# Per-expert loops, slot release and the place of the combine in a mixture-of-experts kernel

## The chip, the cores and the metric

One Trainium2 chip, one core of it. The time is the device time of one execution in microseconds (us), the median of the runs taken; lower is better.

## The reference

One layer of a hybrid encoder over 256 tokens of width 1024, all in float32: a token mixer (attention with a window and a gated linear recurrence), then a mixture of experts. The change touches only the second part and what prepares it:

```python
def moe_ffn(hid, w_router, b_router, w_up, b_up, w_down, b_down):
    logits = (t @ w_router + b_router)            # t: 256 x 1024, 32 experts
    top_logit, top_e = lax.top_k(logits, TOP_K)   # TOP_K = 4
    gate = jax.nn.softmax(top_logit, axis=-1)
    ...
        hu = t_pad[tok] @ w_up[e] + b_up[e]       # 1024 x 2048
        x_glu = jnp.minimum(hu[:, 0::2], SWIGLU_LIMIT)
        x_lin = jnp.clip(hu[:, 1::2], -SWIGLU_LIMIT, SWIGLU_LIMIT)
        act = x_glu * jax.nn.sigmoid(SWIGLU_ALPHA * x_glu) * (x_lin + 1.0)
        return act @ w_down[e] + b_down[e]        # 1024 x 1024
    ...
    y = jax.ops.segment_sum(rows * w_rows[:, None], row_token, num_segments=N + 1)[:N]
```

`y` is then normed, gated and added to the residual.

## The kernel before

Each engine has its own instruction stream, written out by hand, and the streams meet in semaphores. The first part (the mixer) runs to about 350 us, the routing to 371 us; `tab_ready` then starts the expert stage.

**Experts and items.** The router's choice is sorted on the chip. An expert's tokens are cut into items of at most CAP = 32 tokens, and the table `tab` holds, for each place p in the order of work, the number of its first item. With these inputs there are 53 items: by place 3, 1, 1, 1, 2, 1, 1, 2, 1, 4, 1, 1, 2, 1, 5, 1, 1, 2, 1, 1, 2, 1, 3, 1, 1, 2, 1, 4, 1, 1, 2, 1 (counted in the timeline of TensorE). Places are numbered from 0 below.

**Weights.** An expert has 12 pieces of 1 MB: eight of the up matrix (j = 0 to 7) and four of the down matrix (j = 8 to 11). They pass through a ring of 20 slots; piece j of place p lies in slot (12p + j) mod 20. SyncE issues the loads in order (line 410), each behind a wait on the semaphore `slot_used[k]` of its slot (line 399). TensorE increments that semaphore only in the code for the last item of an expert. Place 0's pieces are loaded before the stage begins.

**TensorE** (lines 1020 to 1037) runs through 32 places, written out one after the other, since the slot numbers are constants. A place has its code twice: a loop over all items but the last, behind an If that is skipped where there is one item, and separate code for the last item. The steps of one item:

- `up` (line 956): four bias matmuls (line 960) of `bsel`, which GpSimd's `pick_bias` makes for each item, then 64 matmul instructions (line 967, two for each float32 matmul) over the eight up pieces. After the fourth piece it gathers the next item's tokens (`gather`, line 923); at the end it transposes them (`turn_gathered`, line 931).
- VectorE's `activate` (line 1345) and ScalarE's `sigmoid` (line 641) turn the result `hu` into `act_sb`. TensorE transposes it (`turn_act`, line 981) and ScalarE copies it to `actT` (line 656), or to `act_kept` for the later items of an expert (line 663).
- `down` (line 984): 64 matmul instructions (line 992) over the four down pieces, then the transposition of the gated one-hot matrix (line 1004).
- `combine` (line 936, matmuls on line 943): adds the item's rows, which ScalarE copies on line 647, to the sum `y_ps`, with the matrix that VectorE copies on line 1369. For the last item of an expert it stands behind the next expert's ups, between `turn_gathered` and `turn_act`; for the others right behind their `down`.
- `end_of` (line 1012) loads the next bound from `tab` into a register. It stands between that `combine` and `turn_act`.

`biases` (lines 947 to 954) writes gate times b_down into `y_ps` ahead of all items, at 372.80 us.

## Time and profile before

| | |
|---|---|
| median of 3 runs | 1399.47 us (1393.51 to 1401.44) |
| the profiled execution's own time | 1398.27 us |
| its span in the profile | 1395.9 us |
| TensorE busy with matmuls | 1146.5 us (82%) |
| VectorE / ScalarE busy | 327.3 us (23%) / 318.5 us (23%) |
| HBM read | 465.76 MB |
| expert stage | about 371 to 1386 us |

The expert stage reads 372 pieces of 1 MB. The rows further down come from five views: busy time and DMA share by stretches, DMA queues and issues, TensorE's timeline in order of time, the chain of work that ended last, and all instructions of one source line. "idle before <- releaser" says how long the engine stood still and what ended it; "issue" means that nothing in the profile held it.

### The profile page before, as it was taken

What the parts mean: (1) busy time and instruction counts of PE and PEld (TensorE: products, weight loads), DVE (VectorE), ACT (ScalarE), POOL (GpSimd) and SP (SyncE); (2) the same over time, 40 slices, a digit from 0 to 9 for tenths busy, and PEclk for the clock granted to TensorE, in tenths of its full rate; (3) what the DMA queues carried; (4) which work ended last, traced back from release to release, by engine and by line L of the source; (5) the groups of instructions that cost most, each with busy time, mean ns of one, the idle gap of its engine ahead of it and who ended that gap; (6) DMA issues with size and microseconds to landing.
All of it is one profiled execution on the core that took longest, in us unless ns stands there. A gap on an engine that the chain in (4) does not pass through costs nothing.

```text
span 1395.9 us, 26581 instructions
## 1 busy us (share of the span) xinstructions
PE 1146.5 (82%) x10619; PEld 575.0 (41%) x10619; DVE 327.3 (23%) x831; ACT 318.5 (23%) x614; POOL 49.1 (4%) x130
## 2 busy tenths in 40 slices
PE   2999999997788778586887978988678787868886
PEld 1788777773433323132343423433122332314333
DVE  2134336834321111011111212112011211212112
ACT  1117974201111112111112211221112111111212
POOL 4000000013000000000000000000000000000000
PEclk9999999999599999988999989999889999999998
DMA  9745453773469999999889996699999999998995
GB/s 314 278 149 213 151 212 137 263 293 125 172 247 405 417 417 416 415 415 417 359 330 417 415 418 266 262 415 416 416 417 416 416 415 416 416 418 346 370 416 241
DMA packets 96094, 469.66 MB, mean 336 GB/s; under 512 B 8495, under 2 KB 9753, under 8 KB 60105
## 3 DMA queue, kind: packets, MB, share of 16 engines
q1 hardware_dynamic: 93584, 465.60, 83.0%
q8 instruction: 100, 1.64, 0.5%
q10 hardware_dynamic: 2024, 1.72, 0.4%
q0 software_dynamic: 368, 0.57, 0.2%
q14 instruction: 18, 0.14, 0.0%
HBM read 465.76 MB, written 2.10 MB: 335 GB/s over the span
## 4 chain that ended last, share of the span: by engine, by line
PE 49%; SPq 27%; DMA 11%; DVE 7%; issue 4%; ACT 1%; ACTq 0%; POOLq 0%; POOL 0%; DVEq 0%
SPq L410 27%; PE gate_ps L967 14%; PE y_ps L749 10%; DMA store<-in_w_up_dram 9%; PE bank L992 8%; PE y_ps L829 3%; PE y_ps L861 2%; PE bank L923 2%; DMA b_router_b<-in_b_router_dram 1%; PE y_ps L943 1%; PE gate_ps L981 1%; DVE mod_add L1353 1%; DVE mod_add L1356 1%; DVE mod_add L1349 1%; PE gate_ps L960 1%
## 5 line engine op out<-in xcount | busy, mean ns | idle before, releaser
L967 PE MATMUL gate_ps<-store,mod_add 128*32 128x512 f32 x3392 | 438.1, 642 | 81.6 <-DMA store<-in_w_up_dram 70.9
L967 PEld LDWEIGHTS gate_ps<-store,mod_add 128*32 128x32 f32 x3392 | 108.8, 115 | 334.2 <-issue 186.2
L992 PE MATMUL bank<-store,mod_add 128*32 128x256 f32 x3392 | 204.4, 385 | 28.6 <-issue 11.7
L992 PEld LDWEIGHTS bank<-store,mod_add 128*32 128x32 f32 x3392 | 112.6, 111 | 108.9 <-issue 26.9
L749 PE MATMUL y_ps<-store 128*128 128x256 f32 x656 | 149.4, 385 | 1.9 <-ACT store L526 1.0
L1349 DVE TENSOR_SCALAR mod_add<-gate_ps 128x256 f32<-128x256 f32 x53 | 22.5, 425 | 522.4 <-PE gate_ps L967 522.4
L749 PEld LDWEIGHTS y_ps<-store 128*128 128x128 f32 x656 | 124.1, 192 | 27.0 <-issue 9.3
L639 ACT ACTIVATE pT<-bank 128x256 f32<-128x256 f32 x54 | 20.7, 383 | 282.8 <-PE bank L923 282.8
L1369 DVE COPY kz<-gate_ps 128x256 f32<-128x256 f32 x53 | 22.5, 425 | 249.5 <-PE gate_ps L1004 249.5
L647 ACT ACTIVATE pT<-bank 128x256 f32<-128x256 f32 x53 | 20.3, 383 | 243.2 <-PE bank L992 243.2
L943 PE MATMUL y_ps<-pT,kz 32*128 32x256 f32 x848 | 62.0, 404 | 13.4 <-DVE kz L1369 13.4
L923 PE MATMUL bank<-page_g,sc 128*32 128x256 f32 x864 | 63.7, 401 | 5.7 <-issue 4.2
L643 ACT ACTIVATE mod_add<-mod_add 128x256 f32<-128x256 f32 x53 | 22.1, 417 | 196.3 <-DVE mod_add L1349 196.3
L981 PE MATMUL gate_ps<-ident,mod_add 128*128 128x128 f32 x106 | 23.7, 307 | 47.2 <-DVE mod_add L1356 47.2
L923 PEld LDWEIGHTS bank<-page_g,sc 128*32 128x32 f32 x864 | 29.0, 116 | 55.4 <-issue 45.0
L639 ACT ACT_TABLE_LOAD x32 | 41.1, 1283 | 44.7 <-issue 44.7
L943 PEld LDWEIGHTS y_ps<-pT,kz 32*128 32x128 f32 x848 | 40.1, 186 | 24.3 <-ACT pT L647 18.0
L478 POOL CAST sc<-item_sel 96x32 bf16 (+1 forms) x54 | 11.1, 206 | 1035.0 <-PE gate_ps L967 993.9
L643 ACT ACT_TABLE_LOAD x32 | 41.1, 1283 | 0.6
L981 PEld LDWEIGHTS gate_ps<-ident,mod_add 128*128 128x128 f32 x106 | 11.0, 146 | 64.9 <-issue 34.7
L1338 DVE TENSOR_TENSOR sc<-kz,pos_item 128x64 f32<-128x64 f32 x107 | 23.4, 219 | 51.1 <-issue 51.0
L960 PE MATMUL gate_ps<-mod_mul,sc 96*32 96x512 bf16 x212 | 22.5, 414 | 14.4 <-issue 13.7
(308 smaller groups left out, 908.1 us busy)
## 6 DMA issues: line engine op xcount, KB each, us to landing
store<-in_w_up_dram SPq DMA_DIRECT2D x256, 1024.0 KB, 20.7
store<-in_w_down_dram SPq DMA_DIRECT2D x128, 1024.0 KB, 23.8
store<-in_w_ada_dram SPq DMA_DIRECT2D x12, 2048.0 KB, 9.6
store<-in_w_in_dram SPq DMA_DIRECT2D x10, 2048.0 KB, 8.8
store<-in_w_br_attn_dram SPq DMA_DIRECT2D x2, 2048.0 KB, 9.5
store<-in_w_br_lru_dram SPq DMA_DIRECT2D x2, 2048.0 KB, 11.8
store<-in_w_mix_out_dram SPq DMA_DIRECT2D x2, 2048.0 KB, 8.4
store<-in_x_dram SPq DMA_DIRECT2D x1, 1024.0 KB, 5.6
```

What stands on the lines that cost most here:

```text
L410: sp.dma_start(dst, src).then_inc(w_slot[k], 16)
L639: a.activation(xg_tok, bank[7][:, 0:256], ACT.Copy).then_inc(xg_copied, 1)
L643: a.activation(sig, glu, ACT.Sigmoid, scale=ALPHA).then_inc(sig_ready, 1)
L749: ins = pe.matmul(proj[t % 2], w[:, k, :], uT[:, k, :], start=(k == 0), stop=(k == KT - 1))
L829: ins = pe.matmul(proj[q % 2], w[:, k, :], src[:, k, :], start=(k == 0), stop=(k == KT - 1))
L923: ins = pe.matmul(gathered[32 * c:32 * c + 32, :], oh[:, h, :], u2[:, h, 256 * c:256 * c + 256], start=(h == 0), stop=(h == TH - 1), tile_ ...
L943: ins = pe.matmul(y_ps[:, r, 256 * h:256 * h + 256], ohgT[part, P * h:P * h + P], rows[part, :], start=False, stop=False, skip_group_check ...
L960: pe.matmul(hu[32 * c:32 * c + 32, :], bsel[:, :], b_up_parts[:, 512 * c:512 * c + 512], start=True, stop=False, skip_group_check=True, ti ...
L967: ins = pe.matmul(hu[32 * c:32 * c + 32, :], xgT[:, k % 2, k // 2, :], ring[:, at, 512 * c:512 * c + 512], start=False, stop=(k == KT - 1) ...
L981: ins = pe.transpose(act_turned[:, P * b:P * b + P], act_sb[:, P * b:P * b + P], ident[:, :])
L992: ins = pe.matmul(dn[32 * r:32 * r + 32, 0:256], actT[:, P * b + 32 * q:P * b + 32 * q + 32], ring[:, at, D * b + 256 * r:D * b + 256 * r ...
L1349: v.tensor_scalar(glu, bank[4][:, 0:512:2], LIMIT, None, ALU.min).then_inc(glu_ready, 1)
```

## The change

- TensorE's place becomes two loops over its items, each run at least once: the first does `up`, `gather`, `turn_gathered`, `turn_act`; the second `combine` of the item before, `down`, and the transposition (now `turn_hot`). The code for the last item and the Ifs go. `gather` moves from the middle of `up` to behind it. `combine` always stands ahead of `down`.
- `slot_used` has one semaphore for each of the 12 pieces, incremented by every item. SyncE waits until it has reached the count of items up to the end of the expert that held the slot, a register value from `tab`. `up_done` and `down_done` are two of these semaphores.
- GpSimd makes `bsel` once per expert.
- `y_ps` is started with four matmuls of zeros (`zero_y`); `biases` moves to place 1, behind its first loop. For it VectorE copies `gateT` to other partitions, and b_down's load goes behind the copies of the spread vectors. The first `combine` adds zeros, for which GpSimd writes three tiles.
- ScalarE takes `sigmoid` ahead of `copy_gathered`; `copy_rows` has one more wait (`comb_done`). VectorE's `activate` and `gated_hot` each have one loop instead of a first item and an If.

```diff
@@ SyncE @@
+            items_then = None
             for p in range(1, E):
+                items_before, items_then = items_then, sp.value_load(tab[0:1, p:p + 1], min_val=1, max_val=ITEMS - 2)
                 e = sp.value_load(tab[0:1, p + T_ID:p + T_ID + 1], min_val=1, max_val=E - 1)
                 for j in range(PER):
                     k, used = slot_of(p, j)
                     if used:
-                        sp.wait_ge(slot_used[k], used)
+                        held_by, held_as = divmod(PER * p + j - SLOTS, PER)
+                        sp.wait_ge(slot_used[held_as], items_then if held_by == p - 1 else items_before)
...
-            sp.wait_ge(slot_used[x1_slot], x1_uses + 1)
+            sp.wait_ge(slot_used[KT + 2], items_then)
@@ GpSimd @@
+            g.memset(rows, 0.0).then_inc(rows_ready, 1)
+            g.memset(ohgT, 0.0).then_inc(ohgT_ready, 1)
+            g.memset(zero, 0.0).then_inc(zero_ready, 1)
...
-            with g.Fori(0, n_items) as i:
-                g.wait_ge(up_done, i + 1)
-                pick_bias(i + 1).then_inc(bsel_ready, 1)
+            with g.Fori(1, E) as p:
+                first = g.value_load(tab[0:1, bass.ds(p, 1)], min_val=1, max_val=ITEMS - 2)
+                g.wait_ge(up_done, first)
+                pick_bias(first).then_inc(bsel_ready, 1)
@@ ScalarE @@
             def copy_rows(i):
                 a.wait_ge(down_done, i + 1)
+                a.wait_ge(comb_done, i + 1)
...
+                sigmoid(first)
                 copy_gathered(first + 1)
-                sigmoid(first)
@@ TensorE @@
+            def zero_y():
+                pe.wait_ge(zero_ready, 1)
+                for r in range(4):
+                    pe.matmul(y_ps[:, r, :], zero[0:1, 0:P], zero[0:1, :], start=True, stop=False, skip_group_check=True)
...
-                pe.wait_ge(rows_ready, i + 1)
-                pe.wait_ge(ohgT_ready, i + 1)
+                pe.wait_ge(rows_ready, i + 2)
+                pe.wait_ge(ohgT_ready, i + 2)
...
             def biases():
+                pe.wait_ge(gateT_ready, 1)
+                pe.wait_ge(b_down_in, 16)
...
+                ins.then_inc(y_biased, 1)
+                pe.wait_ge(y_biased, 1)
...
-                pe.wait_ge(bsel_ready, i + 1)
+                pe.wait_ge(bsel_ready, p + 1)
...
-                    if k == KT - 1:
-                        ins.then_inc(up_done, 1)
-                    elif last:
-                        ins.then_inc(slot_used[at], 1)
-                    if k == 3:
-                        gather(i + 1)
-                turn_gathered(i + 1, slot_used[at] if last else None)
+                    ins.then_inc(slot_used[k], 1)
...
             gather(0)
-            biases()
+            zero_y()
             turn_gathered(0)
             first, end = 0, end_of(0)
             pe.wait_ge(b_up_ready, 1)
             for p in range(E):
-                with pe.If(first + 1 < end):
-                    with pe.Fori(first, end - 1) as i:
-                        up(i, p, False)
-                        if p:
-                            pe.wait_ge(ohgT_ready, first)
-                        turn_act(i)
-                up(end - 1, p, True)
-                if p:
-                    combine(first - 1)
+                with pe.Fori(first, end) as i:
+                    up(i, p)
+                    gather(i + 1)
+                    turn_gathered(i + 1)
+                    pe.wait_ge(ohgT_ready, first + 1)
+                    turn_act(i)
                 following = end_of(p + 1) if p < E - 1 else None
-                turn_act(end - 1)
-                with pe.If(first + 1 < end):
-                    with pe.Fori(first, end - 1) as i:
-                        down(i, end, p, False)
-                        combine(i)
-                down(end - 1, end, p, True)
+                if p == 1:
+                    biases()
+                with pe.Fori(first, end) as i:
+                    combine(i - 1).then_inc(comb_done, 1)
+                    down(i, p)
+                    pe.wait_ge(act_stored, end)
+                    turn_hot(i)
                 first, end = end, following
@@ VectorE @@
+            v.tensor_copy(gateT_y, gateT).then_inc(gateT_ready, 1)
...
-                activate(first)
-                with v.If(first + 1 < end):
-                    with v.Fori(first + 1, end) as i:
-                        activate(i)
-                gated_hot(first)
-                with v.If(first + 1 < end):
-                    with v.Fori(first + 1, end) as i:
-                        gated_hot(i)
+                with v.Fori(first, end) as i:
+                    activate(i)
+                with v.Fori(first, end) as i:
+                    gated_hot(i)
```

## Rows read from the trace of the kernel before

**Rows 1.** Busy by stretch: PE, PEld, DVE, ACT, POOL, then clock, DMA share, GB/s.

```profile
390.00:405.00 15.00, 11.92 (x120) 3.90 (x116) 4.15 (x12) 2.07 (x6) 0.41 (x2) 1.00 0.20 84
405.00:680.00 275.00, 216.99 (x2262) 82.03 (x2258) 40.65 (x117) 46.30 (x84) 2.68 (x13) 0.90 1.01 411
...
705.00:712.00 7.00, 6.39 (x111) 3.72 (x112) 1.03 (x3) 0.80 (x2) 0.00 (x0) 1.00 0.21 85
...
845.00:857.00 12.00, 10.41 (x108) 3.31 (x103) 2.07 (x6) 1.18 (x3) 0.21 (x1) 1.00 0.05 21
...
1294.00:1379.00 85.00, 72.08 (x826) 31.19 (x822) 15.65 (x45) 18.87 (x33) 1.03 (x5) 0.96 1.00 407
```

**Rows 2.** DMA issues of the page, with size and median us to landing.

```profile
store<-in_w_up_dram SPq DMA_DIRECT2D x256, 1024.0 KB, 20.7
```

**Rows 3.** TensorE's timeline, start of the expert stage and an inner item of place 0.

```profile
370.94 1.93 PE L923 MATMUL bank<-page_g,sc 128*32 128x256 f32 x16 [1.49 <-DVE sc L1338]
372.80 7.19 PE L951 MATMUL y_ps<-store,mod_mul 32*128 32x256 f32 x16
...
381.12 5.51 PE L967 MATMUL gate_ps<-store,mod_add 128*32 128x512 f32 x32
...
393.31 0.40 PE L960 MATMUL gate_ps<-mod_mul,sc 96*32 96x512 bf16 x4
...
403.69 0.40 PE L960 MATMUL gate_ps<-mod_mul,sc 96*32 96x512 bf16 x4
```

**Rows 4.** The chain that ended last, places 29 and 30: start, us, what.

```profile
1312.01 1.29 issue
...
1317.14 0.86 PE bank L923 x16
1318.00 3.49 PE gate_ps L967 x32
...
1323.32 0.45 PE gate_ps L981 x2
...
1323.79 0.39 ACT mod_add L656
...
1324.85 4.56 issue
1329.41 5.82 PE bank L992 x60
```

**Rows 5.** ScalarE's and VectorE's timeline behind an item's ups in place 0.

```profile
411.89 0.42 DVE L1349 TENSOR_SCALAR mod_add<-gate_ps 128x256 f32<-128x256 f32 x1 [8.16 <-PE gate_ps L967]
412.35 0.42 ACT L643 ACTIVATE mod_add<-mod_add 128x256 f32<-128x256 f32 x1 [3.51 <-DVE mod_add L1349]
```

**Rows 6.** TensorE's timeline, second loop of place 9, and an item at the low clock.

```profile
698.17 1.15 PE L943 MATMUL y_ps<-pT,kz 32*128 32x256 f32 x16 [0.61 <-DVE kz L1369]
...
659.78 6.12 PE L967 MATMUL gate_ps<-store,mod_add 128*32 128x512 f32 x32
```

**Rows 7.** TensorE's sequencer by line: ns min/median/max (load of a bound, branches).

```profile
L1012 PEldq TENSOR_LOAD <-cols x32: 302/308/486, 373.4 to 1354.4; - x32
L1021 PEldq COMPARE_BRANCH  x32: 70/274/4267, 374.3 to 1364.4; - x32
L1022 PEldq COMPARE_BRANCH  x21: 76/76/244, 392.9 to 1345.7; - x21
L1033 PEldq COMPARE_BRANCH  x21: 64/69/228, 418.9 to 1361.2; - x21
```

**Rows 8.** DMA queues from 371 to 1396 us: packets, MB, share of 16 engines.

```profile
q8 instruction: 88, 1.44, 0.6%
```

**Rows 9.** The last weight load on SyncE's queue, and TensorE's last downs.

```profile
L410 SPq DMA_DIRECT2D store<-in_w_down_dram x1: 4166/4166/4166, 1354.5 to 1354.5; - x1
DMA to landing us min/median/max: 24.6/24.6/24.6
...
1378.84 3.66 PE L992 MATMUL bank<-store,mod_add 128*32 128x256 f32 x64 [0.47 <-ACT mod_add L656]
```

More of the change, by code:

```diff
@@ L148, in hybrid_block @@
         w_router_sb = of_x(KT, E)
-        b_down_sb = of_x(D, rows=E)
         lg, gt, eq, eq_n, mask, gate, posm = (of_x(TH, E) for _ in range(7))
@@ L288, in hybrid_block @@
         w_slot = [sem(f"w_slot{k}") for k in range(SLOTS)]
-        slot_used = [sem(f"slot_used{k}") for k in range(SLOTS)]
-        up_done = sem("up_done")
-        down_done = sem("down_done")
+        slot_used = [sem(f"slot_used{j}") for j in range(PER)]
+        up_done, down_done = slot_used[KT - 1], slot_used[PER - 1]
         oh_ready = sem("oh_ready")
@@ L313, in hybrid_block @@
         x1_back = sem("x1_back")
+        comb_done = sem("comb_done")
+        zero_ready = sem("zero_ready")
+        b_down_in = sem("b_down_in")
+        gateT_ready = sem("gateT_ready")
         y_biased = sem("y_biased")
@@ L615, in _ @@
                      .then_inc(spread_copied, 1)
+            a.wait_ge(mod_vec, 3)
+            a.dma_start(b_down_y, b_down.rearrange("l e d -> (l e) d")).then_inc(b_down_in, 16)
             for h in range(TH):
@@ L659, in _ @@
                     with a.Fori(first + 1, end) as i:
+                        sigmoid(i)
                         copy_gathered(i + 1)
-                        sigmoid(i)
                         a.wait_ge(actT_done, i + 1)
@@ L925, in gather, with turn_gathered @@
                 ins.then_inc(gather_done, 1)
-            def turn_gathered(i, freed=None):
+            def turn_gathered(i):
                 pe.wait_ge(xg_copied, i + 1)
@@ L947, in biases, with up @@
             def biases():
+                pe.wait_ge(gateT_ready, 1)
+                pe.wait_ge(b_down_in, 16)
                 for h in range(TH):
                     for r in range(4):
-                        ins = pe.matmul(y_ps[:, r, 256 * h:256 * h + 256], gateT[:, P * h:P * h + P],
-                                  b_down_sb[:, 256 * r:256 * r + 256], start=(h == 0), stop=False, skip_group_check=True)
-                        if h == TH - 1 and r == 3:
-                            ins.then_inc(y_biased, 1)
-            def up(i, p, last):
-                pe.wait_ge(bsel_ready, i + 1)
+                        ins = pe.matmul(y_ps[:, r, 256 * h:256 * h + 256], gateT_y[:, P * h:P * h + P],
+                                        b_down_y[:, 256 * r:256 * r + 256], start=False, stop=False,
+                                        skip_group_check=True, tile_position=(96, 0))
+                ins.then_inc(y_biased, 1)
+                pe.wait_ge(y_biased, 1)
+            def up(i, p):
+                pe.wait_ge(bsel_ready, p + 1)
                 for c in range(4):
@@ L982, in turn_act, with down @@
                 ins.then_inc(actT_done, 1)
-            def down(i, end, p, last):
+            def down(i, p):
                 pe.wait_ge(actT_ready, i + 1)
@@ L1220, in _ @@
             v.wait_ge(mod_vec, 3)
-            link(v.tensor_copy(gate2_rows[64:P, :], mod_add[64:P, 2, :]))
+            for _, kept, row2 in gate2_rows:
+                link(v.tensor_copy(kept, row2))
             v.wait_ge(proj_evac, T_END - 1)
```

41 lines of the change are left out of this document (13 added, 28 removed).

## The prediction

> **What bounds the kernel now.** TensorE is busy for 82% of the span, but that is an average, so I read the stretches first [rows 1]. From 371 us on the kernel reads 372 pieces of 1 MB; from 405 to 680 us the DMA share is 1.01 at 411 GB/s, and one piece takes 1.0486 MB / 0.414 = 2.53 us, an expert 30.4 us. A place with one item costs TensorE about 15 us (below), so in most places TensorE waits for weights and what it saves there is lost. The DMA engines stand still only where a place has many items and holds its slots: [rows 1] shows 390 to 405 us (place 0, three items; share 0.20), 705 to 712 (place 9, four items) and 845 to 857 (place 14, five items; share 0.05). There are seven such stretches, with 680 to 684, 878 to 889, 1262 to 1266 and 1287 to 1294, some 50 us in all. A load is issued about 20.7 us before it lands [rows 2], eight pieces ahead, so a delay of TensorE shows in the end only when it exceeds some 20 us. So the end is set by turns: by DMA, then by TensorE from the landing of a heavy place's ups to the release of its slots, then by DMA again, and in the last 85 us by both side by side.
>
> **The item's period: `gather`.** An inner item takes 403.69 - 393.31 = 10.38 us [rows 3]. The gather inside `up` is 0.86 us of it [rows 4]. Behind the last up matmul (1318.00 + 3.49 = 1321.49) TensorE must wait for `act_sb` until 1323.32, 1.83 us [rows 4]. The edit puts the gather into that gap. What then has to fit: gather 0.86, its drain about 0.2, ScalarE's copy 0.38, handing over 0.05, two transposes 0.37: 1.86 us. ScalarE must be free for the copy: `sigmoid` now comes first and runs 0.5 to 0.9 us behind the ups (412.35 against VectorE's start at 411.89) [rows 5], before the gather is done, so it does not collide. The gap is filled to the brim and the item saves 0.86 us at the full clock. VectorE's copy of `xgT` (0.42 us) ends some 0.1 us before the next ups want it, behind `turn_act` and the four bias matmuls. Bounds: a saving of 0.86, or nothing where the copy comes late. At the low clock (1.2 GHz in place of 2.4; 32 up matmuls in 6.12 us [rows 6], where a chain row at the full clock has 3.49 [rows 4]) the gather alone takes 1.7 us and the item loses about 1 us. Where the ups wait for DMA, gather and its place cost nothing.
>
> **`combine` and the bound.** Between `turn_act` and `down` TensorE waited only for ScalarE's copy, 1323.79 to 1324.2, 0.47 us [rows 4], and in a place with several items not at all. Now `end_of` and `combine` stand there. The bound's load takes 0.31 us plus 0.17 of register work [rows 7]; it ran in the sequencer under the old `combine`, now it starts with `turn_act` (0.37 us of issue), so with the loop's branch about 0.35 us come through (0 to 0.6). `combine` takes 1.15 us [rows 6]. A single-item place: -0.86 + 0.35 + 1.15 - 0.47 = +0.2 us, nothing. A place with n items: -0.86n + 1.5. In the second loop nothing moves: `combine` still follows the transposition of the item before and waits the same 0.61 us for VectorE [rows 6]. The wait `comb_done` ends before `down` begins; queued behind it are only ScalarE's copies, which need that `down` anyway.
>
> **Heavy places.** The first item's gather was hidden by DMA waits in places 9, 14 and 27, so n - 1 items save. Place 9: -3 x 0.86 + 1.5 = -1.1; its first item ended at the low clock (the 6.12 us row is its successor), which may cost 1, so I take -0.6. Place 14: -4 x 0.86 + 1.5 = -1.9. Place 27: -1.1. Sum -3.6 us; bounds -5 and +5 (no saving at all: 3 x 1.5).
>
> **Start.** `biases` (7.19 us at the low clock) leaves the path ahead of the first ups [rows 3]. In its place: `zero_y`, four 512-column bfloat16 matmuls, by the columns and the low clock about 0.43 us each, 1.7 us, then transposes and copy about 1.1 us. The first ups start near 375.8 in place of 381.12: 5.3 us sooner. But TensorE runs at the low clock there until about 385 (the row of 5.51 us mixes both). If the clock rises at the same moment, half of it counts: 2.65. Three gathers save 2.6, `combine` and load cost 1.5: place 0 releases its last slots 3.7 us sooner, and the stall of 390 to 405 us shrinks by that. Bounds: 1 (clock rises later) to 6.4 (all 5.3 count). `biases` itself comes back in place 1 at 3.6 us full clock, (half of 7.19), behind that place's ups: those have just freed eight slots, 20 us of loads, and SyncE is eight pieces ahead [rows 2], so it is hidden; without that cover it costs 3.6 us. Behind the moved `end_of` and `biases` nothing else of TensorE's queue is due.
>
> **Instructions.** TensorE's code per place is written once, not twice. From 371 us on 88 instruction packets, 1.44 MB, take 0.6% of 1025 us, 6.2 us of all DMA engines [rows 8], 0.07 each, and they share the engines with the weights. 88 / 32 = 2.75 per place; about half go, some 40: -2.8 us (bounds 0, if other engines' code is behind them, and -3.1).
>
> **Tail.** From 1294 to 1379 us DMA and TensorE are both busy [rows 1]. The last piece lands at 1354.5 + 24.6 = 1379.1; TensorE needs it for the last quarter of the downs, at 1378.84 + 2.75 = 1381.6 [rows 9]. TensorE can gain 2.4 us there before DMA holds it. Its stalls without a cause in the profile: 1.29 and 4.56 us, then 5.82 us for downs that take 3.6 [rows 4]; with 0.50 and 1.24 elsewhere, near 10 us. The first of them is the If's branch, which takes 0.27 us in the median and up to 4.27 [rows 7]. The Ifs go, so I expect most of it to go and the 2.4 us cap to hold; taken -2.2, bounds 0 and -2.4.
>
> **Edits at nothing.** `pick_bias` once a place: GpSimd's 0.2 us lay in the gap, one fewer wait. SyncE's register waits release at the same item as before; its extra load of 0.3 us falls where it is 20 us ahead. One ScalarE table load less per place lay beside the ups. The POOL memsets lie in a wait of 77 us, b_down's load behind the spread copies has 90 us to land, VectorE's second row copy (0.42 us) lies ahead of a 5.6 us wait. The last load (`out` back into x1) waits for the third down piece, up to 1.8 us later, with 7 us to spare.
>
> **Sum.** -3.7 - 3.6 - 2.8 - 2.2 = -12.3 us. Against the profiled execution: 1398.3 - 12.3 = 1386.0. The median of the runs lies 1.2 us higher: 1387.2, forecast 1387.
>
> **Rivals.**
> 1. *Gap not hidden.* The copy of the gathered tokens comes late in each item, so `gather` saves nothing and `combine` costs: start 2.65 - 1.5 = -1.2, heavies +4.5, instructions -2.8, tail -2.2: -1.7, 1398 us. For it: a margin of 0.1 us. Against it: each term is from a row.
> 2. *Stalls and packets stay.* Fetching isn't tied to the doubled code; only start and heavy places give: -7.3, 1392 us. For it: some stalls, as the 4.56 us one, lie in straight code.
> 3. *Loops that refetch (slower).* A loop's return misses its code as the If's branch did, at about 2.9 us (between its median and its longest). It decides where DMA waits for TensorE: returns in places 0, 9, 14, 27 and 30 are 2 x (2 + 3 + 4 + 3 + 1) = 26, 75 us: 1398 - 12 + 75, about 1462; at only one return in six it is break-even. Against it: the 42 returns of the old loops, with bodies of the same size, took at most 0.24 us [rows 7].
> 4. *The clock rises sooner and stalls vanish wholly:* start -6.4, heavies -5, -3.1, -2.4: about -17, 1382 us.
>
> The old loops' returns are short here. The Trainium skill (Runtime: NRT & Kernel Launch, Instruction fetch mechanics) says a taken branch whose target isn't in the current page window forces a fetch of it, and that kernels therefore prefer full unrolling. By that rule the skipped If is the dear branch and the short return is not, and the trace agrees, with 4.27 against 0.24 us; were the window left by a return, the rule would give rival 3.
>
> **Chances.** Forecast 0.60, rival 2 0.16, rival 1 0.12, rival 4 0.08, rival 3 0.04. Range: from rival 4's side to rival 1's, 1380 to 1397. What can be told from no change is 0.5%, 7 us, with 1392.5 as the line. Faster: most of the forecast (0.54), 4, and half of 2: 0.70. Same: 0.23. Slower: 0.07, rival 3 and the far side of 1.
>
> **What would show it.** DMA share near 0 in 390 to 405 us for 3.7 us less; the inner item at 9.5 us in place of 10.38; about 48 instruction packets from 371 us on; no branch of TensorE over 1 us; the last piece's landing setting the last downs. Wrong if the gap behind the ups grows beyond 2.1 us, or if `biases` in place 1 leaves the DMA engines idle.

## The result, and the profile after

The changed kernel takes 1378.09 us in the median of four runs (1375.98 to 1379.21), beside 1400.16 us (1393.51 to 1401.44) for the kernel before on the same chip: a ratio of 0.985, 95% interval [0.982, 0.988]. The forecast was 1387, range 1380 to 1397. So the sign is right, but the gain of 22 us is nearly twice the 12.3 us of the sum, and the time lies below the range.

The profiled execution took 1375.98 us, its span is 1374.1 (before: 1398.27 and 1395.9). A row of its DMA queues from 371 us on:

```profile
q8 instruction: 46, 0.75, 0.3%
```

88 instruction packets have become 46 [rows 8]: the forecast said about 48.

Where the time went is read from TensorE's rows at the points where the pace changes hands. A heavy place (0, 9, 14, 27) takes over when the last piece of its up matrix has landed, and gives the pace back to DMA when the downs of its last item begin and free their slots. In the kernel before, these points are the following rows (last downs of place 0; then for places 9, 14 and 27 the ups behind the last landing, and the last downs):

```profile
425.56 3.66 PE L992 MATMUL bank<-store,mod_add 128*32 128x256 f32 x64
654.89 1.93 PE L967 MATMUL gate_ps<-store,mod_add 128*32 128x512 f32 x8 [1.44 <-DMA store<-in_w_up_dram]
710.67 3.66 PE L992 MATMUL bank<-store,mod_add 128*32 128x256 f32 x64
817.86 1.06 PE L967 MATMUL gate_ps<-store,mod_add 128*32 128x512 f32 x8 [1.82 <-DMA store<-in_w_up_dram]
887.97 3.66 PE L992 MATMUL bank<-store,mod_add 128*32 128x256 f32 x64
1240.05 1.07 PE L967 MATMUL gate_ps<-store,mod_add 128*32 128x512 f32 x8 [1.46 <-DMA store<-in_w_up_dram]
1292.21 3.66 PE L992 MATMUL bank<-store,mod_add 128*32 128x256 f32 x64
```

and in the changed kernel, with its last weight load behind them:

```profile
420.81 3.66 PE L1001 MATMUL bank<-store,mod_add 128*32 128x256 f32 x64
648.19 1.07 PE L982 MATMUL gate_ps<-store,mod_add 128*32 128x512 f32 x8 [0.64 <-DMA store<-in_w_up_dram]
699.84 3.66 PE L1001 MATMUL bank<-store,mod_add 128*32 128x256 f32 x64
805.23 1.07 PE L982 MATMUL gate_ps<-store,mod_add 128*32 128x512 f32 x8 [0.65 <-DMA store<-in_w_up_dram]
872.36 3.66 PE L1001 MATMUL bank<-store,mod_add 128*32 128x256 f32 x64
1221.37 1.07 PE L982 MATMUL gate_ps<-store,mod_add 128*32 128x512 f32 x8 [1.43 <-DMA store<-in_w_up_dram]
1273.00 3.66 PE L1001 MATMUL bank<-store,mod_add 128*32 128x256 f32 x64
...
L413 SPq DMA_DIRECT2D store<-in_w_down_dram x1: 4161/4161/4161, 1335.3 to 1335.3; - x1
DMA to landing us min/median/max: 23.2/23.2/23.2
```

The last weight lands at 1379.1 before [rows 9] and at 1335.3 + 23.2 = 1358.5 after. With the start of the first gather as the stage's start (370.94 and 371.19), this gives four parts:

| part | before | after | gained, us |
|---|---|---|---|
| start: first gather to place 0's last downs | 54.6 | 49.6 | 5.0 |
| the four stretches paced by DMA (last downs of 0, 9, 14, 27 to the next landing named) | 775.5 | 767.3 | 8.2 |
| places 9, 14, 27: landing to last downs | 55.8 + 70.1 + 52.2 | 51.7 + 67.1 + 51.6 | 4.1 + 3.0 + 0.5 |
| end: last landing to the end of the span | 16.8 | 15.6 | 1.2 |

These are 22.0 us; the stage began 0.2 us later, which leaves the 21.8 us between the spans. The largest part is the one paced by DMA, 2.0 + 1.8 + 3.1 + 1.4 us in its four stretches. It hardly shows in the mean rate. Stretches of place 9 and of DMA alone before (columns as in [rows 1]):

```profile
640.00:720.00 80.00, 66.62 (x728) 25.57 (x732) 12.44 (x36) 10.73 (x24) 0.82 (x4) 0.91 0.88 354
...
895.00:1210.00 315.00, 250.63 (x2768) 97.40 (x2764) 50.00 (x144) 58.02 (x104) 3.30 (x16) 0.95 1.02 416
```

and of places 9 and 14 and of DMA alone after:

```profile
640.00:720.00 80.00, 70.60 (x826) 30.19 (x830) 16.07 (x44) 10.48 (x26) 0.42 (x2) 0.96 0.93 381
...
790.00:895.00 105.00, 91.93 (x1040) 37.92 (x1044) 19.55 (x54) 13.74 (x32) 0.42 (x2) 0.95 0.82 332
895.00:1210.00 315.00, 251.65 (x2720) 95.41 (x2712) 52.19 (x144) 42.13 (x91) 2.29 (x11) 0.91 1.02 417
```

416 or 417 GB/s, but a piece counts as landed only when all of it is there. How the engines finish shows in the last 2 us ahead of the last landing, before and then after:

```profile
1377.00:1379.00 2.00, 1.11 (x18) 0.47 (x14) 1.73 (x5) 0.48 (x3) 0.00 (x0) 1.00 0.77 307
```

```profile
1356.40:1358.40 2.00, 0.65 (x12) 0.13 (x4) 0.00 (x0) 0.00 (x0) 0.00 (x0) 1.00 1.03 414
```

Before, part of the engines are done while others still carry the last piece (share 0.77); after, all are busy to the end (1.03). The reader should note the clock column too: from 895 to 1210 the mean granted clock fell from 0.95 to 0.91, and nothing was lost, because DMA sets the pace there. In place 9 it rose from 0.91 to 0.96, and there it counts.

TensorE's timeline after, place 0, then the second items of places 9 and 14, and the last downs:

```profile
376.07 9.54 PE L982 MATMUL gate_ps<-store,mod_add 128*32 128x512 f32 x64
...
388.09 0.40 PE L975 MATMUL gate_ps<-mod_mul,sc 96*32 96x512 bf16 x4
...
396.75 0.44 PE L939 MATMUL bank<-ident,pT 128*128 128x128 f32 x2 [0.49 <-ACT pT L646]
397.35 0.41 PE L990 MATMUL gate_ps<-ident,mod_add 128*128 128x128 f32 x2 [0.15 <-DVE mod_add L1358]
397.82 0.40 PE L975 MATMUL gate_ps<-mod_mul,sc 96*32 96x512 bf16 x4
...
651.69 0.40 PE L975 MATMUL gate_ps<-mod_mul,sc 96*32 96x512 bf16 x4
...
661.42 0.40 PE L975 MATMUL gate_ps<-mod_mul,sc 96*32 96x512 bf16 x4
...
808.76 0.40 PE L975 MATMUL gate_ps<-mod_mul,sc 96*32 96x512 bf16 x4
...
818.49 0.40 PE L975 MATMUL gate_ps<-mod_mul,sc 96*32 96x512 bf16 x4
...
1358.54 1.07 PE L1001 MATMUL bank<-store,mod_add 128*32 128x256 f32 x16 [1.49 <-DMA store<-in_w_down_dram]
```

An inner item takes 397.82 - 388.09 = 9.73 us (10.38 before [rows 3]): `gather`, its copy and the transposes fill the gap behind the ups but for 0.49 + 0.15 us. The second items of places 9 and 14 take 9.73 us as well. Before, they took 13.27 and 12.28, from these two pairs of rows of the kernel before:

```profile
659.38 0.62 PE L960 MATMUL gate_ps<-mod_mul,sc 96*32 96x512 bf16 x4
...
672.65 0.40 PE L960 MATMUL gate_ps<-mod_mul,sc 96*32 96x512 bf16 x4
...
821.37 0.40 PE L960 MATMUL gate_ps<-mod_mul,sc 96*32 96x512 bf16 x4
...
833.65 0.40 PE L960 MATMUL gate_ps<-mod_mul,sc 96*32 96x512 bf16 x4
```

They ran partly at the low clock: in place 9 32 up matmuls took 6.12 us [rows 6] against 3.49 [rows 4]. That is a surplus which the sum did not have, and what most of the experiments go after. The low clock at the start ends sooner too. Two microseconds each of the kernel before and of the kernel after:

```profile
384.00:386.00 2.00, 2.00 (x16) 0.44 (x12) 0.00 (x0) 0.00 (x0) 0.00 (x0) 0.77 1.01 426
```

```profile
380.00:382.00 2.00, 2.00 (x16) 0.44 (x12) 0.00 (x0) 0.00 (x0) 0.00 (x0) 0.73 1.04 438
```

Both are 0.50 ahead of it and 1.00 behind, so the clock rises at about 384.9 before and 381.1 after, 3.8 us sooner. The sequencer's own view, as in [rows 7], shows the branches:

```profile
L1024 PEldq COMPARE_BRANCH  x53: 67/83/244, 387.7 to 1352.4; - x53
L1033 PEldq COMPARE_BRANCH  x53: 67/78/232, 411.8 to 1358.8; - x53
```

The two loops end 106 times, never in more than 0.244 us: rival 3 is out, and the skipped If with its 4.27 us is gone.

### The profile page after: what moved, and what is told of

It reads as the page before. It is cut to its first block, busy times and chain, and to the rows that moved or that the text cites. A ratio compares the mean times of both kernels' runs of the same rounds, so it can differ in the third digit from the quotient of the medians.

```text
span 1374.1 us, 27164 instructions
## 1 busy us (share of the span) xinstructions
PE 1148.2 (84%) x10639; PEld 572.9 (42%) x10639; DVE 335.7 (24%) x833; ACT 276.9 (20%) x582; POOL 46.8 (3%) x112
## 4 chain that ended last, share of the span: by engine, by line
PE 44%; SPq 26%; DMA 19%; DVE 6%; issue 3%; ACT 1%; ACTq 0%; POOLq 0%; POOL 0%; DVEq 0%
SPq L413 25%; DMA store<-in_w_up_dram 15%; PE gate_ps L982 12%; PE y_ps L757 10%; PE bank L1001 6%; PE y_ps L837 3%; PE y_ps L955 2%; PE y_ps L869 2%; DMA store<-in_w_down_dram 2%; DMA b_router_b<-in_b_router_dram 1%; PE y_ps L769 1%; PE bank L718 1%; PE gate_ps L990 1%; PE gate_ps L975 1%; DVE mod_add L1355 1%
## 5 line engine op out<-in xcount | busy, mean ns | idle before, releaser
L982 PE MATMUL gate_ps<-store,mod_add 128*32 128x512 f32 x3392 | 426.1, 640 | 83.1 <-DMA store<-in_w_up_dram 83.0
L757 PE MATMUL y_ps<-store 128*128 128x256 f32 x656 | 149.3, 385 | 1.9 <-DMA store<-in_w_in_dram 1.0
L1001 PEld LDWEIGHTS bank<-store,mod_add 128*32 128x32 f32 x3392 | 104.8, 112 | 97.6 <-issue 24.3
L955 PE MATMUL y_ps<-pT,kz 32*128 32x256 f32 x864 | 66.9, 423 | 37.8 <-issue 24.0
L655 ACT ACTIVATE pT<-bank 128x256 f32<-128x256 f32 x53 | 20.4, 384 | 288.6 <-PE bank L1001 288.6
L955 PEld LDWEIGHTS y_ps<-pT,kz 32*128 32x128 f32 x864 | 44.8, 193 | 49.7 <-issue 31.6
L939 PE MATMUL bank<-ident,pT 128*128 128x128 f32 x108 | 24.3, 308 | 26.8 <-ACT pT L646 26.8
L484 POOL CAST sc<-item_sel 96x32 bf16 (+1 forms) x32 | 6.7, 210 | 992.1 <-PE gate_ps L982 951.8
L939 PEld LDWEIGHTS bank<-ident,pT 128*128 128x128 f32 x108 | 11.1, 144 | 54.4 <-ACT pT L646 53.6
L837 PE MATMUL y_ps<-store 128*128 128x256 f32 x128 | 28.1, 380 | 1.1 <-ACT store L563 1.1
L837 PE MATMUL y_ps<-page_g,store 128*128 128x256 f32 x128 | 28.1, 380 | 0.3 <-PE y_ps L837 0.3
## 6 DMA issues: line engine op xcount, KB each, us to landing
store<-in_w_down_dram SPq DMA_DIRECT2D x128, 1024.0 KB, 23.2
```

The lines of the kernel that those rows point to most:

```text
L757: ins = pe.matmul(proj[t % 2], w[:, k, :], uT[:, k, :], start=(k == 0), stop=(k == KT - 1))
L837: ins = pe.matmul(proj[q % 2], w[:, k, :], src[:, k, :], start=(k == 0), stop=(k == KT - 1))
L939: ins = pe.transpose(turned[:, P * b:P * b + P], xg_tok[:, P * b:P * b + P], ident[:, :])
L955: ins = pe.matmul(y_ps[:, r, 256 * h:256 * h + 256], ohgT[part, P * h:P * h + P], rows[part, :], start=False, stop=False, skip_group_check ...
L982: ins = pe.matmul(hu[32 * c:32 * c + 32, :], xgT[:, k % 2, k // 2, :], ring[:, at, 512 * c:512 * c + 512], start=False, stop=(k == KT - 1) ...
L1001: ins = pe.matmul(dn[32 * r:32 * r + 32, 0:256], actT[:, P * b + 32 * q:P * b + 32 * q + 32], ring[:, at, D * b + 256 * r:D * b + 256 * r ...
```

## The experiments

Theory A: the gain is moved work (start, items, packets, tail), each by its own size. Theory B: besides, the gather in the gap keeps TensorE's granted clock high into the heavy places. The result leaves both standing. Each ratio is to the kernel before on the same chip. The last four columns are the parts of the table above, in us, from the one execution of each that was profiled.

| run | edit | median us | ratio [95%] | start | DMA paced | 9, 14, 27 | end |
|---|---|---|---|---|---|---|---|
| before | | 1400.2 | | 54.6 | 775.5 | 178.0 | 16.8 |
| changed | | 1378.1 | 0.985 [0.982, 0.988] | 49.6 | 767.3 | 170.4 | 15.6 |
| e1_gather_mid | gather back inside the ups | 1403.1 | 1.004 [1.003, 1.006] | 54.0 | 767.1 | 188.3 | 15.9 |
| e2_bias_first | biases back ahead of place 0 | 1380.0 | 0.989 [0.986, 0.993] | 56.7 | 767.2 | 170.4 | 14.1 |
| e3_code_twice | TensorE's code twice again | 1388.0 | 0.994 [0.993, 0.996] | 49.3 | 774.6 | 171.9 | 20.1 |
| e4_before_warm | before, with filler matmuls | 1396.2 | 0.999 [0.997, 1.001] | 54.2 | 774.1 | 177.7 | 16.5 |
| e5_bound_early | changed, bound loaded sooner | 1374.1 | 0.983 [0.981, 0.985] | 48.0 | 767.2 | 169.4 | 14.2 |
| e6_extra_gather | changed, with a useless gather | 1388.0 | 0.993 [0.991, 0.995] | 51.1 | 767.3 | 180.9 | 14.2 |
| e7_before_gather | before, gather moved alone | 1385.6 | 0.992 [0.989, 0.994] | 52.0 | 776.0 | 168.5 | 16.4 |
| e8_combine_gap | e3, `combine` in the gap | 1377.8 | 0.985 [0.981, 0.988] | 46.9 | 774.7 | 169.6 | 14.9 |
| e9_changed_again | the changed kernel | 1377.5 | 0.984 [0.981, 0.986] | 48.6 | 767.1 | 175.0 | 14.2 |
| e10_bound_again | e5 again | 1372.6 | 0.981 [0.978, 0.984] | 47.5 | 767.2 | 171.0 | 14.2 |
| e11_once_gap | e5, `combine` in the gap | 1374.7 | 0.981 [0.980, 0.983] | 48.6 | 766.9 | 172.1 | 15.7 |
| e12_bound_beside | e5 again | 1374.8 | 0.982 [0.980, 0.984] | 47.9 | 767.3 | 169.6 | 14.2 |

Two things limit what one trace can tell. The stage itself began between 368.8 and 373.5 us, and for one and the same kernel at 373.5, 369.6 and 372.8 (e5, e10, e12), so spans differ by up to 4 us that no edit made; the four columns leave that out. And the clock differs from one execution to the next: e9, which is the changed kernel, ran the first downs of place 14 at the low clock (4.8 us in place of 3.6), and its heavy places took 4.6 us longer than in the first trace.

### The gather's place: e1, e7, e6

e1, the changed kernel with the gather where it was (and ScalarE's copy ahead of the sigmoid again):

```diff
                     ins.then_inc(slot_used[k], 1)
+                    if k == 3:
+                        gather(i + 1)
...
                     up(i, p)
-                    gather(i + 1)
                     turn_gathered(i + 1)
```

> The changed kernel with one part undone: the gather stands again behind the fourth up piece, and ScalarE copies the gathered tokens ahead of the sigmoid. The theory that the gather's new place gives what its period shows (9.73 us an inner item in place of 10.38): the item goes back to about 10.4 us, and places 0, 9, 14 and 27 release their slots 2, 3, 4 and 3 items' worth later, 12 x 0.65 = 8 us, so about 1386 us. The rival that the gain in the heavy places is mostly TensorE's granted clock, which happened to be high there in the new kernel: 1378 to 1381 us, and the period of the items grows but DMA's stalls do not by as much.

Measured 1403.1 us, 25 us more than the changed kernel and slower than the kernel before. No theory had said that. The item's period is back at 10.6 us, which is 0.87 more, and 12 items of it can't carry 25 us. The timeline of e1 in place 9:

```profile
656.70 0.41 PE L992 MATMUL gate_ps<-ident,mod_add 128*128 128x128 f32 x2 [1.60 <-DVE mod_add L1359]
...
657.41 5.34 PE L982 MATMUL gate_ps<-store,mod_add 128*32 128x512 f32 x32
...
691.40 1.47 PE L955 MATMUL y_ps<-pT,kz 32*128 32x256 f32 x16 [0.78 <-issue]
692.80 4.97 PE L1003 MATMUL bank<-store,mod_add 128*32 128x256 f32 x64
```

The ups come at 5.34 us in place of 3.64 at the full clock, and in the same place the downs at 4.97 in place of 3.66: low clock again inside the heavy place, the ups behind an idle gap of 1.60 us and the downs behind gaps of 1.58 and 0.78. All four heavy places of e1 have such slow first downs (5.2, 4.9, 5.3 and 4.3 us); the trace of the kernel before, whose inner gaps are as empty but whose `combine` fills the last item's gap to 0.43 us, has none (3.6 in all four). The profiled execution of e1 is no exception: the mean granted clock of e1's nine runs is 0.908 to 0.919, of eight runs of the changed kernel 0.922 to 0.933. That suggests theory B, and two runs test it. e7 takes the kernel before and moves only the gather (with the sigmoid first on ScalarE):

```diff
-                    if k == 3:
-                        gather(i + 1)
+                gather(i + 1)
                 turn_gathered(i + 1, slot_used[at] if last else None)
```

> The kernel before with one part of the change alone: the gather behind the ups, and ScalarE's sigmoid ahead of the copy. Code for the last item, the combine in the gap and the biases stay as before. The theory that the gather's place carries most of the gain: the inner item takes 9.7 us in place of 10.4 to 10.6, the places with many items save 8 to 12 us, and the time falls to about 1386 to 1390. The rival that the new place pays only together with the combine's (the gap now holds gather, transposes and combine, about 2.4 us against 1.95 to 2.1): for last items nothing is saved, some 6 us in all, 1392 to 1394 us.

1385.6 us: 12 us from this one edit, 9.5 of them in places 9, 14 and 27 and 2.6 at the start. e6 keeps the changed kernel's filled gap and adds a second gather, of no use, inside the ups, so that the item is again as long as e1's but its gap stays filled:

```diff
                     ins.then_inc(slot_used[k], 1)
+                    if k == 3:
+                        gather(i + 1, extra=True)
```

> The changed kernel with a second, useless gather behind the fourth up piece; the one behind the ups stays, so that nothing but 0.86 us of TensorE's work is added to each item. Moving the gather back into the ups cost 25 us where 12 items of 0.87 us on the path are 10. The theory that the other 15 us are TensorE's granted clock, which falls when the gap behind the ups is empty: here the gap stays full, the clock stays up in the heavy places, and the time rises by 10 to 12 us only, to about 1388 to 1390. The rival, that work inside the ups itself costs 25 us (by delaying the slots or the chain behind): about 1403 us.

1388.0 us: 10 us more than the changed kernel, 15 less than e1, with the same item period. Stretches of places 9 and 14, of e1:

```profile
640.00:720.00 80.00, 67.49 (x736) 27.28 (x728) 12.86 (x38) 11.46 (x24) 0.21 (x1) 0.91 0.86 347
790.00:895.00 105.00, 87.61 (x984) 37.59 (x980) 18.47 (x53) 15.08 (x33) 0.41 (x2) 0.93 0.75 305
```

and of e6:

```profile
640.00:720.00 80.00, 69.81 (x821) 30.17 (x817) 15.65 (x43) 10.10 (x25) 0.41 (x2) 0.96 0.89 364
790.00:895.00 105.00, 89.33 (x1064) 38.43 (x1056) 19.11 (x53) 13.26 (x31) 0.41 (x2) 0.98 0.78 319
```

The clock is lower in e1 (0.91 and 0.96, 0.93 and 0.98). By parts e1 is 2.9 us behind e6 at the start, 7.4 in places 9, 14 and 27 and 1.7 at the end, 12.0 in all. From the second item to the end of the first downs, which would be as long in both at the full clock, places 9, 14 and 27 take 3.3, 3.4 and 1.7 us longer, all of it in matmuls at the low clock; the first items differ by 1.0 the other way. At the start 1.6 us are the same kind of slow downs; the other 1.3 are chance, since the clock rose 3.0 us later in e1 (381.5 and 378.4) while both kernels still ran the same code.

So e1's 25 us are 10 of gather work put back on the path (e6 against the changed kernel) and 15 of emptied gap, of which some 10 are seen as low clock; e1's profiled execution was the fastest of its nine (1398.5), so 3 us or more of the 15 are in no trace. The 25 us hold for the new order of steps. In the old one, where `combine` fills the last item's gap, the same move is worth the 12 us of e7.

Over all traces theory B shows in the second items. In the eleven traces in which the gather stands behind the ups, the second items of places 9, 14 and 27 take 9.7 to 9.9 us (10.6 in e6, with its extra work), 33 of 33 at the full clock. In the three others, before, e4 and e1, five of nine take 12.2 to 13.3 us.

e4 asks the same of the kernel before in another way: two extra matmuls behind six of the eight up pieces in the first items of places 9 and 14 only, while they wait for DMA.

```diff
                     if k == 3:
                         gather(i + 1)
+                    elif warm and k < KT - 1:
+                        pe.wait_ge(ohgT_ready, i)
+                        for _ in range(2):
+                            pe.matmul(bank[5][:, 0:256], ident[:, :], u2[:, 0, 0:256], start=True, stop=True)
```

> The kernel before, with two extra float32 matmuls (128x256, results never read) behind each up piece but the fourth and the last of the first item of places 9 and 14, where TensorE waits for weights anyway; the first item of these places gets its own code for it. The theory that TensorE's low clock at the entry of the heavy places (655 to 665 and 822 to 825 us) cost the kernel before some 3.5 and 1.9 us: the clock stays high, the second item of place 9 takes 10.4 us in place of 13.3, and the time falls by 4 to 6 us to about 1395. The rival that the clock costs nothing there, because DMA or the slots decide: no change, 1400 us.

The whole time hardly moved (1396.2, interval with 1 in it), where 4 to 6 us had been expected. A row of its timeline in place 27:

```profile
1239.20 6.03 PE L967 MATMUL gate_ps<-store,mod_add 128*32 128x512 f32 x32
```

The mean clock in the two places with filler is 0.98 and 1.00, and they are 2.1 and 1.8 us shorter than before. The cure is not whole: the second item of place 9 still took 12.2 us, against 13.3 before and 10.4 at the full clock. Place 27, which the edit does not touch, is 3.5 us longer, because a low stretch now falls on its second item (13.2 us, row of 6.03 us). So the price of a low stretch in a heavy place is shown, 2 to 3 us each; and a cure at two places went with trouble at a third. Whether the filler moved it there, or chance did, one trace can't say.

### The biases: e2

```diff
             zero_y()
+            biases()
...
-                if p == 1:
-                    biases()
```

> The changed kernel with the bias matmuls back ahead of the first item (behind the four matmuls of zeros, with a wait between). The forecast's theory: the start lost 5.3 us of work at the low clock, of which 2.7 to 5.3 us count; place 0 releases its slots that much later, so 1381 to 1384 us. The rival, that they are hidden nowhere better in place 1 and the clock rises with the work done: no difference, 1378 us.

1380.0 us; by the ratios some 6 us more than the changed kernel (0.989 against 0.985, with intervals that overlap), by the medians 2. The profiled executions are clearer: the stage began 1.9 us sooner in e2, and its start took 56.7 us in place of 49.6, so the biases (7.19 us at the low clock) count with 7.1 us. The stretches paced by DMA (767.2) and the heavy places (170.4) are those of the changed kernel, so in place 1 the biases are hidden. Against the kernel before, the start gained less, 5.0 us, as the four matmuls of zeros and the later `combine` cost there; the forecast said 3.7.

### The code once: e3, e8

e3 writes TensorE's loop bodies twice again, the last item apart, with an If around the loop; order and work stay as in the changed kernel.

```diff
-                with pe.Fori(first, end) as i:
-                    up(i, p)
+                with pe.If(first + 1 < end):
+                    with pe.Fori(first, end - 1) as i:
+                        first_half(i)
+                first_half(end - 1)
```

> The changed kernel with TensorE's code for each place written twice again: an If with a loop over all items but the last, and separate code for the last item, in the new order of steps. The theory that the doubled code costs through instruction packets and the skipped If: about 88 packets from 371 us on in place of 46, branches of up to 3 or 4 us again, DMA-bound stretches at 414 to 415 GB/s in place of 417, in all 3 to 5 us, 1381 to 1383 us, with stalls without a cause in the last 85 us. The rival that the code's size costs nothing on the path: 1378 us.

1388.0 us, 10 more than the changed kernel; expected were 3 to 5. The packets are back (89, 1.46 MB from 371 us on), and with them the slower DMA: the four stretches paced by it take 774.6 us in place of 767.3. This splits all fourteen traces. The five with TensorE's code twice (88 to 90 packets: before, e3, e4, e7, e8) have 774.1 to 776.0 us, the nine with the code once (45 to 50 packets) 766.9 to 767.3. In the last 2 us ahead of the last landing, too, the DMA share is 0.72 to 0.81 in the five and 1.01 to 1.04 in the nine. So that the doubled code costs 7 to 8 us of DMA is shown. That its packets do it, by holding up a piece of weights on those engines that carry them, is argued only: by their share of all 16 engines (0.6% against 0.3% of 1025 us) they take 3 us.

Stalls that the profile gives no releaser are back as well. The If's branch in e3's sequencer, and its timeline in place 29 and at the very end:

```profile
L1031 PEldq COMPARE_BRANCH  x32: 70/332/6127, 372.2 to 1349.0; - x32
```

```profile
1304.23 7.09 PE L982 MATMUL gate_ps<-store,mod_add 128*32 128x512 f32 x49 [2.90 <-issue]
...
1367.22 4.23 PE L1001 MATMUL bank<-store,mod_add 128*32 128x256 f32 x48 [3.42 <-issue]
```

The last one lies in straight code, among the 64 last downs, and from 1365 us on the DMA engines move no more than 33 GB/s there, so from then to 1367.2 it delays the end one for one: from the last landing to the end e3 takes 20.1 us in place of 15.6. The forecast had priced the stalls up to the last landing only, where DMA caps them at 2.4.

The Trainium skill (Runtime: NRT & Kernel Launch, Instruction fetch mechanics) says that a taken branch out of the current window forces a fetch, and draws from it that kernels prefer full unrolling. The 6.1 us of the If here agree with the first half. No run here is without loops, so none tests the second; but more straight code did not pay here: written twice it lost 10 us, and stalls of 2.9 and 3.4 us came in straight code too.

e8 is e3 with `combine` between `turn_gathered` and `turn_act` of the last item, as before the change:

```diff
                     turn_gathered(i + 1)
+                    if fill:
+                        combine(first - 1).then_inc(comb_done, 1)
                     pe.wait_ge(ohgT_ready, first + 1)
```

> The kernel with TensorE's code written twice (run at 1388 us, packets and Ifs as before the change), and in it the combine put back: for an expert's last item between the transposition of the gathered tokens and that of the activation of the next expert's last item, for the others behind their downs. Gather and biases stay in their new places. The theory that the combine's new place costs what it adds between turn_act and down, 1.15 us and what the loop's start adds, in each of places 0, 9, 14 and 27: 4 to 6 us come back, 1382 to 1384 us. The rival, that the gap behind the ups is full with the gather and cannot take the combine too: nothing comes back, 1388 us.

1377.8 us, 10 below e3, where 4 to 6 were expected. The last weight lands 4.2 us sooner (1364.6 and 1360.4), and the end is 5.2 us shorter (20.1 and 14.9), as the stall of 3.42 us and the low clock behind it are not in e8. Its other late stalls are: it stands still for 2.25 and 1.17 us between 1296 and 1318 us, with DMA at the pace, and nothing is lost there. So e8 is no proof that doubled code is free: it pays the same 7.4 us in the stretches paced by DMA as e3, and earns most of it back with `combine` in the gap (from its last item to the downs of a heavy place 10.5 us in place of 11.5) and with a clock that rose soon.

### The bound: e5, e10, e12, and with `combine` e11

The idle 24.0 us ahead of `combine` are 30 waits of 0.9 us. e5 moves one line:

```diff
+                following = end_of(p + 1) if p < E - 1 else None
                 with pe.Fori(first, end) as i:
                     up(i, p)
...
-                following = end_of(p + 1) if p < E - 1 else None
```

> The changed kernel with TensorE's load of the next bound moved from between the two loops to the head of the place, ahead of the first ups. The changed kernel stands still 0.77 to 0.88 us between the transposition of the activation and the combine, once per place. If that is the bound's load (0.31 + 0.17 us and what follows), the idle time falls to 0.3 us or less, and places 0, 9, 14 and 27 and the tail release some 0.5 us sooner each: 2 to 2.5 us, about 1376 us. The rival, that the wait is the loop's own start, leaves 0.8 us and the time as it was.

TensorE's waits by group in the changed kernel, and then in e5 (idle us, times, mean):

```profile
PE y_ps L955 <- issue: 24.0, 30, 0.9
```

```profile
PE y_ps L955 <- issue: 1.8, 9, 0.3
```

The wait goes and 4 us with it: 1374.1, by the ratios 3. It was run again beside the changed kernel:

> The changed kernel once more, on the same chip as the two kernels beside it, so that they can be compared with it: 1376 to 1380 us by every theory.

> The changed kernel with the bound loaded at the head of the place, once more, beside the changed kernel itself. Its first run gave 1374.1 us where the changed kernel had 1378.1 on another chip. If the 0.8 us of idle time per place that it removed count in places 0, 9, 14, 27 and in the tail: 2 to 4 us below the changed kernel. If the difference was the chip's: the same time.

1377.5 against 1372.6 on one chip, 4.8 us, by the ratios 3.6. 22 us of idle time were removed, and only what lay where DMA did not set the pace counts: from its last item to its first downs each of the four heavy places takes 10.9 us in place of 11.5, which is 2.6 us in all. The rest is not told apart from the spread of the clock. e11 adds `combine` in the gap to it, under an If inside the single loop body; e12 is e5 beside it.

```diff
                     turn_gathered(i + 1)
+                    with pe.If(end < i + 2):
+                        combine(first - 1).then_inc(comb_done, 1)
...
                 with pe.Fori(first, end) as i:
-                    combine(i - 1).then_inc(comb_done, 1)
                     down(i, p)
                     pe.wait_ge(act_stored, end)
                     turn_hot(i)
+                    with pe.If(i + 1 < end):
+                        combine(i).then_inc(comb_done, 1)
```

> A version put together from what the runs showed: TensorE's code once per place as in the change, gather behind the ups, biases in place 1, bound loaded at the head of the place, and the combine back in the gap behind the ups. It stands in the first loop under an If that is true for the last item only, and in the second loop under an If for all but the last, both in front of 32 instructions only. The combine's return gave 10 us with the code written twice, the single code 10 us, the early bound 4 to 5 us, part of which is the combine's 0.8 us of waiting already counted: 1364 to 1369 us. The rival, that the skipped Ifs cost their branch again in every item (0.2 to 3 us): 1372 us or more.

> The changed kernel with the early bound, beside the version above on the same chip: 1372 to 1375 us.

1374.7 and 1374.8: no gain, where e11 was expected at 1364 to 1369. e11's timeline, last item of place 9:

```profile
678.83 1.15 PE L955 MATMUL y_ps<-pT,kz 32*128 32x256 f32 x16
```

`combine` sits in the gap without a wait, as meant, and from its last item to its first downs a heavy place takes 10.5 us in place of 10.9. Still the profiled execution of e11 was not ahead. Its stage began 3.4 us sooner than e12's (369.35 and 372.76), which no edit did, and it ended 1.0 us later: the start is 0.8 us longer, the heavy places 2.5, the end 1.5. The branches of the new Ifs took 0.37 us at most. What lost the time was not settled; the clock rose 2.4 us later than in e12, counted from the stage's start, and the end held matmuls at the low clock. Part of the expectation was an error of its own: it took e3's 10 us for the single code and e8's 10 us for the `combine` as if they added up, but both hold the same stall at e3's end. The version to keep is e5: its medians lie below the changed kernel's in all of its three runs.

## Why the prediction was right, and where it was wrong

- **What bounds the kernel** held: DMA and the heavy places set the end by turns, and what TensorE lost in between (a clock of 0.91 in place of 0.95) cost nothing.
- **Instructions: the first step that failed.** The count held (46 for 48 packets), the price did not. That the packets "share the engines with the weights" was turned into time by their share of all 16 engines, -2.8 with -3.1 as the bound; the stretches paced by DMA got 8.2 us shorter, and e3 and e8 lost 7.3 and 7.4 of them again by the doubled code alone. It is the largest term of the gain. The sum spread the packets evenly over the engines. That a piece of weights has to wait for the last of its engines fits the share of 0.77 ahead of the last landing, but is not shown to be the cause.
- **Heavy places: the second step that failed.** -3.6 for all three; measured 4.1 + 3.0 + 0.5 = 7.6. The moved work gave less than said: an inner item saves 0.67 to 0.86 us there, and the last item with `combine` and bound costs 1.07 more than before where 0.64 was said, which makes 0.3, 1.3 and 0.5 us, 2.1 in all. The other 5.5 us are TensorE's clock, for which the sum had put down a loss ("its first item ended at the low clock ..., which may cost 1"). Second items at the low clock vanished: 13.27 - 10.44 = 2.8 us in place 9 and 12.28 - 10.58 = 1.7 in place 14, and place 9's first item ended at the full clock, 1.0 us. The 6.12 us item was in the trace of before [rows 6]; it was read as something to live with, while the edit filled the idle gap behind each item's ups. The size is partly luck: in e9, the same kernel again, the heavy places took 175.0 us, 3.0 less than before and not 7.6.
- **The item** held in its time, 9.73 us where 9.5 was said, but place 0 saved 0.65 us an item for the 0.86 predicted. The gap took the gather, its copy and both transposes; TensorE still waits there 0.49 us for ScalarE's copy and 0.15 for VectorE's product. The copy on which rival 1 rested came in time.
- **The bound** was undersized: 0.35 us predicted (0 to 0.6), 0.77 to 0.81 measured in the heavy places. Taking out the whole wait was worth 3 to 5 us (e5, e10); the error is about half of the wait.
- **Start**: -3.7 predicted, 5.0 measured. The first ups started at 376.07 (375.8 said). The step "if the clock rises at the same moment, half of it counts" is what missed: it rose 3.8 us sooner, so that item 2 of place 0 began 5.2 us sooner, inside the bound of 6.4. Here too some is luck: counted from the stage's start, the clock rose after 7.0 to 10.1 us in the kernels without biases there, though their code is nearly the same up to that point.
- **Tail**: -2.2 predicted, under a cap of 2.4 by the last landing. Behind the landing 1.2 us were gained, and the downs wait for the last weight (1.49 us), as said. The stalls of [rows 4] went, but they had lain where DMA set the pace. What their end is worth is not in this term: the last stretch paced by DMA took 86.6 to 86.9 us in all five traces with doubled code, with stalls of 4.56 us (before) or of 2.25 and 1.17 (e8).
- **Edits at nothing** held as far as seen: `biases` in place 1 took 6.54 us, partly at the low clock, and the stretch that holds it is 227.4 us, against 227.1 in e2 without it.
- **Rivals.** 1, 2 and 3 are out. 4 (1382) was nearest and had 0.08: the clock earlier and the stalls gone. But it had -3.1 for the packets and no higher clock inside the heavy places, so the range ended 2 us too high.

Left open: how some 43 packets come to cost 8 us, why the low clock falls on one item and not on another (in e4 it is in place 27 and not in place 14), and what e11 lost.

## What to carry to other kernels

Price anything that shares the DMA engines with the stream that sets the pace by the time at which pieces land, and not by its share of all engines: the packets of the doubled code took 0.3% more of the engines' time, and the code cost 7 to 8 us in 775. Before summing an edit, look for rows at the low clock inside the stretches where TensorE sets the pace, and ask what the edit does to the idle time around them: here emptying a gap of 2 us in each item cost 15 us, the work put back on the path 10. Price a wait by the stretch it lies in, since 22 us of waits removed were worth 3 to 5. A stall without a releaser has its full price only behind the last landing, so the tail deserves a look of its own. And compare two traces from a point that the edit does not touch: here the stage began up to 4 us apart in one and the same kernel.

## What was not expected of the hardware

- The same gather, 0.87 us of work, was worth 25 us of 1400 by its place (e1), and 12 in the old order of steps (e7). The mean granted clock (e1 against the changed kernel) was 0.91 against 0.96 and 0.93 against 0.95 in the stretches of places 9 and 14.
- Doubled code slowed the weights by 7 to 8 us in 767 without showing in the mean rate (416 and 417 GB/s). The last load took 24.4 to 24.6 us from issue to landing in the five traces with 88 to 90 instruction packets, and 23.1 to 23.2 in the nine others.
- A skipped If took up to 6.1 us (e3), while 106 short loop ends took at most 0.24 us. Straight code stalled for 3.42 us, and went on stalling when the weights' transfers had ended.
- Loading a loop bound onto TensorE's sequencer costs 0.30 us for the load, and 0.8 to 0.9 us as the gap between two matmuls that it separates.
